# Moving a decode batch's pooling sums behind the first prompt tile, and four smaller moves with it

## The edit

The sample's four window sums on GpSimd, and the sample's gate gain, move from the prologue into the turn of tile 0, behind the mask and the queries of tile 1. The four differences on VectorE move behind tile 0's output additions. Blocks 1 to 4 of w_up are issued together in the prologue, where only block 1 was. For tiles 1 to 3 the row columns and spreads on TensorE move to just behind the numerators, and their copy on VectorE to just behind the denominators. The sample's down product goes to PSUM bank 6 in place of bank 0, and its wait for the last state update goes.

```diff
@@ TensorE, loop over the tiles
                 if t in LATE_TR:
                     xn_tr('xn', n, 128)
                     numerators(t)
+                    row_columns(t + 1)
+                    row_spread(t + 1)
                     gates(n)
                 else:
                     if n < NT:
                         gates(n)
                     fill(t, 'g')
                     numerators(t)
+                    if t + 1 < EARLY:
+                        row_columns(t + 1)
+                        row_spread(t + 1)
                 if n < NT:
                     fm('u', n)
...
                 if t + 1 < EARLY:
-                    row_columns(t + 1)
-                    row_spread(t + 1)
                     fm('q', n)
@@ TensorE, sample_down
-                te.wait_ge(S('cs_drained'), 15)
...
-                        ins = te.matmul(PS[0][:, c * 64:(c + 1) * 64], lhsT=wdn[f // 4][:, f % 4, c * 128:(c + 1) * 128],
+                        ins = te.matmul(PS[6][:, c * 64:(c + 1) * 64], lhsT=wdn[f // 4][:, f % 4, c * 128:(c + 1) * 128],
@@ VectorE, prologue
             pool_z(0)
             xnt(2)
-            ve.wait_ge(S('us_sums'), 1)
-            for g, src in enumerate((Ua4[:, 0], Ub4[:, 0], Ua4[:, 2], Ub4[:, 2])):
-                samp(stt(Zs[:, g, :]...
@@ VectorE, loop over the tiles
                 den(t)
+                if t + 1 < EARLY:
+                    columns(t + 1)
...
-                if t + 1 < EARLY:
-                    columns(t + 1)
                 cf(t)
...
                 out_add(t, 0)
                 out_add(t, 1)
+                if t == 0:
+                    ve.wait_ge(S('us_sums'), 1)
+                    for g, src in enumerate((Ua4[:, 0], Ub4[:, 0], Ua4[:, 2], Ub4[:, 2])):
+                        samp(stt(Zs[:, g, :]...
@@ GpSimd, prologue
-            up_block(1)
-            (copy and four sums of the sample)
+            for i in range(1, 5):
+                up_block(i)
             head_gains(0, 1)
             head_gains(1, 2)
-            head_gains(SAMP, 3)
@@ GpSimd, loop over the tiles
                     mask(t + 1)
                     queries(t + 1)
+                if t == 0:
+                    (copy and four sums of the sample)
+                    head_gains(SAMP, 3)
                 if t + 2 < NT:
                     head_gains(t + 2, t + 4)
...
-                if t == 0:
-                    up_block(2)
-                    up_block(3)
-                    up_block(4)
```

More of the change, by code:

```diff
@@ L1357, in dve_program @@
             xnt(2)
-            ve.wait_ge(S('us_sums'), 1)
-            U4, Ua4, Ub4 = [b[:].rearrange("p (g j) i -> p g j i", j=16) for b in (Us, Usa, Usb)]
-            for g, src in enumerate((Ua4[:, 0], Ub4[:, 0], Ua4[:, 2], Ub4[:, 2])):
-                samp(stt(Zs[:, g, :].rearrange("p (j t) -> p j t", t=4), src[:, :, 15:19], 1.0 / WIN[g], U4[:, g, :, 15:19],
-                         ALU.mult, ALU.subtract), 'zs%d' % g)
             W = colSw
@@ L1425, in dve_program @@
                 out_add(t, 1)
+                if t == 0:
+                    ve.wait_ge(S('us_sums'), 1)
+                    U4, Ua4, Ub4 = [b[:].rearrange("p (g j) i -> p g j i", j=16) for b in (Us, Usa, Usb)]
+                    for g, src in enumerate((Ua4[:, 0], Ub4[:, 0], Ua4[:, 2], Ub4[:, 2])):
+                        samp(stt(Zs[:, g, :].rearrange("p (j t) -> p j t", t=4), src[:, :, 15:19], 1.0 / WIN[g], U4[:, g, :, 15:19],
+                                 ALU.mult, ALU.subtract), 'zs%d' % g)
                 fill(t, 'out')
@@ L1458, in dve_program @@
                     ve.wait_ge(S('sd_filled'), 1)
-                    ve.tensor_copy(out=sdT[:].rearrange("p c t -> p (c t)"), in_=PS[0][:]).then_inc(S('sd_copied'), 1)
+                    ve.tensor_copy(out=sdT[:].rearrange("p c t -> p (c t)"), in_=PS[6][:]).then_inc(S('sd_copied'), 1)
                 if n >= 2 and half == 0:
@@ L1627, in pool_program @@
                     queries(t + 1)
+                if t == 0:
+                    ge.wait_ge(S('us_copy'), 1)
+                    ge.wait_ge(S('spool_in'), 16)
+                    ge.tensor_copy(out=Us[:, :, 15:19], in_=uSs[:].rearrange("p (a t) -> p a t", t=4)).then_inc(S('us_ready'), 1)
+                    ge.wait_ge(S('us_ready'), 1)
+                    tt(Usa[:, :, 1:19], Us[:, :, 1:19], Us[:, :, 0:18], ALU.add).then_inc(S('ss'), 1)
+                    tt(Usb[:, :, 3:19], Usa[:, 16:64, 3:19], Usa[:, 16:64, 1:17], ALU.add)._wait_ge(S('ss'), 1).then_inc(S('ss'), 1)
+                    tt(Usa[:, 32:64, 7:19], Usb[:, 16:48, 7:19], Usb[:, 16:48, 3:15], ALU.add)._wait_ge(S('ss'), 2).then_inc(S('ss'), 1)
+                    tt(Usb[:, 32:48, 15:19], Usa[:, 48:64, 15:19], Usa[:, 48:64, 7:11], ALU.add)._wait_ge(S('ss'), 3).then_inc(S('us_sums'), 1)
+                    head_gains(SAMP, 3)
                 if t + 2 < NT:
```

## The computation

```python
def mixer_inputs(x, norm_g, w_in, b_gate):
    p = jnp.einsum('btd,dc->btc', rmsnorm(x, norm_g), w_in)      # u | q | k | v | o | gates
    ...

def pool_mix(u_ext, pos, w_pool, pool_scale):                    # windows 2, 4, 8, 16
    ...
    for g, w in enumerate(POOL_WINDOWS):
        wsum = cs[:, POOL_CTX + 1:, sl] - cs[:, POOL_CTX + 1 - w:POOL_CTX + 1 - w + T, sl]
        outs.append(jnp.einsum('btc,cd->btd', wsum / cnt - u_tok[:, :, sl], w_pool[g]))
    ...

def block(x, pool_ctx, pos, run_mlstm, ...):
    u, q, k, v, o, ig, lf = mixer_inputs(x, norm1, w_in, b_gate)
    u_ext = jnp.concatenate([pool_ctx, u], axis=1)
    pool_out = pool_mix(u_ext, pos, w_pool, pool_scale)
    h, mstate = run_mlstm(q, k, v, ig, lf)                       # chunked matrix memory with a running maximum
    x = x + mixer_output(pool_out, h, o, head_gain, w_out, x.dtype)
    x = x + channel_mixer(x, norm2, w_up, w_down)                # square(relu(. @ w_up)) @ w_down
    return x, u_ext[:, -POOL_CTX:], mstate
```

## Baseline

| | us |
|---|---|
| median of 3 runs (826.33 to 831.09) | 828.89 |
| the profiled execution, slowest core | 825.5 |
| its span in the trace | 824.4 |
| TensorE busy | 760.3 (92%) |
| VectorE busy | 401.8 (49%) |
| ScalarE busy | 358.7 (44%) |
| GpSimd busy | 175.5 (21%) |

### Profiler output for the unedited kernel

How to read it: one execution, slowest core, us unless ns; L and a number is a source line. 1 busy time by engine, 2 the same in 40 slices (tenths; PEclk the granted TensorE clock), 3 DMA queues, 4 the chain that set the end, 5 groups by cost and what they waited for, 6 DMA issues and landing times.

```text
span 824.4 us, 19377 instructions; the slowest of 8 cores (819.3 to 824.4 us)
## 1 busy us (share of the span) xinstructions
PE 760.3 (92%) x6859; PEld 531.5 (64%) x6859; DVE 401.8 (49%) x902; ACT 358.7 (44%) x885; POOL 175.5 (21%) x228
## 2 busy tenths in 40 slices
PE   2878779999999999999999999989999999989997
PEld 2657657877877877877877777878444444464443
DVE  1555653666666766755756845633114233222212
ACT  4263665567567567567567565333001010101102
POOL 4063433133132132132131242121101010000000
PEclk9996999999999999999999999999999999989999
DMA  9998699332332332432312239989535757353411
GB/s 161 169 208 129 121 185 157 92 109 61 92 102 63 96 86 74 102 83 73 92 62 74 75 77 153 189 158 184 179 103 180 249 189 238 128 206 115 157 74 51
DMA packets 65693, 104.99 MB, mean 127 GB/s; under 512 B 23216, under 2 KB 38512, under 8 KB 63808
## 3 DMA queue, kind: packets, MB, share of 16 engines
q1 hardware_dynamic: 51344, 77.06, 29.9%
q0 software_dynamic: 13824, 26.35, 22.2%
q10 hardware_dynamic: 432, 0.35, 0.1%
HBM read 93.38 MB, written 36.70 MB: 158 GB/s over the span
## 4 chain that ended last, share of the span: by engine, by line
PE 84%; issue 5%; DVE 4%; ACT 3%; DMA 2%; POOL 1%; DVEq 0%; ACTq 0%; POOLq 0%
PE B L696 27%; PE B L374 25%; PE B L347 10%; PE B L500 7%; PE B L358 6%; DMA wk<-w_in 2%; PE B L328 1%; PE B L669 1%; PE B L381 1%; PE B L336 1%; PE B L414 1%; DVE xnT L1042 1%; ACT Dt L710 1%; PE B L660 0%; PE B L440 0%
## 5 line engine op out<-in xcount | busy, mean ns | idle before, releaser
L374 PE MATMUL B<-xn2T,wup 128*128 128x256 bf16 x2048 | 240.2, 274 | 6.4 <-ACT rr L710 3.1
L696 PE MATMUL B<-wdn,aTl 128*128 128x512 bf16 x1024 | 222.7, 379 | 0.0
L374 PEld LDWEIGHTS B<-xn2T,wup 128*128 128x128 bf16 x2048 | 197.2, 98 | 36.3 <-issue 9.9
L696 PEld LDWEIGHTS B<-wdn,aTl 128*128 128x128 bf16 x1024 | 99.5, 98 | 119.3
L1042 DVE TENSOR_TENSOR ast<-rr 128x512 bf16<-128x512 f32 x116 | 96.7, 838 | 118.1 <-ACT rr L710 109.6
L1042 DVE TENSOR_TENSOR xt<-xt,B 128x512 f32<-128x512 f32 (+1 forms) x68 | 46.6, 687 | 173.9 <-PE B L696 139.0
L710 ACT ACTIVATE rr<-B 128x512 f32<-128x512 f32 x132 | 78.2, 595 | 120.6 <-PE B L374 109.8
L710 ACT ACTIVATE junk<-xt 128x1024 bf16<-128x1024 f32 (+2 forms) x18 | 18.2, 1009 | 215.4 <-DVE xt L1042 215.4
L500 PE MATMUL B<-w_out_sb,mixT 128*128 128x512 bf16 (+1 forms) x272 | 61.6, 379 | 5.8 <-issue 2.8
L1497 POOL TENSOR_SCALAR_AFFINE_SELECT Dt<-Dt 128x512 f32<-128x512 f32 x16 | 10.5, 655 | 229.6 <-ACT Dt L710 209.9
L500 PEld LDWEIGHTS B<-w_out_sb,mixT 128*128 128x128 bf16 (+1 forms) x272 | 25.5, 98 | 40.5 <-issue 12.6
(11 more groups left out here) (232 smaller groups left out, 929.0 us busy)
## 6 DMA issues: line engine op xcount, KB each, us to landing
aTd<-ast SPq DMA_DIRECT2D x56, 256.0 KB, 2.7
aTl<-aTd SPq DMA_DIRECT2D x14, 1024.0 KB, 7.0
xt<-xp SPq DMA_DIRECT2D x16, 512.0 KB, 4.7
wup<-w_up POOLq DMA_DIRECT2D x8, 1024.0 KB, 21.4
wdn<-w_down POOLq DMA_DIRECT2D x32, 256.0 KB, 9.2
yp<-xt SPq DMA_DIRECT2D x15, 512.0 KB, 6.2
x2d<-xt SPq DMA_DIRECT2D x14, 512.0 KB, 2.9
xt<-x2d SPq DMA_DIRECT2D x14, 512.0 KB, 8.3
```

The source lines that it names most:

```text
L374: ins = te.matmul(b[:, hf * 256:(hf + 1) * 256], lhsT=wup[f // 4][:, k, (f % 4) * 128:(f % 4 + 1) * 128], rhs=xn2T[g % 2][:, k, :], start= ...
L696: ins = te.matmul(b[0:rows_, :], lhsT=av[:, f, 0:rows_], rhs=wdn[f // 4][:, f % 4, half * 512:(half + 1) * 512], start=f == 0, stop=f == 31)
```

## Expected

The prediction took TensorE to bound the kernel, hardly waiting from 160 us on. Its terms, 7.5 - 1.5 + 3 + 4.5 = 13.5 us off 828.9, gave 815.5 us, range 809.5 to 821.5, faster 0.93.

## Timing with the edit

New time over old: 0.9933, so faster.

The changed kernel takes 824.3 us (median of 12 runs) against 829.2 us for the kernel before, timed beside it. The ratio is 0.9933, with a 95% interval of 0.9912 to 0.9954: faster by 0.7%, about 5 us, where 13.5 us were forecast. (Two of the 12 runs, in which one die was disturbed, are left out of the ratio.) The profiled execution took 823.7 us, with a span of 822.7 us on its slowest core, which is now core 1.

A forecast was written before the change was run, and what follows sets the result against it.

The forecast's parts named there:

- The wait taken away: At tile 0, the sample's sums and differences leave the path in front of Pt, where TensorE waits 8.29 us: 7.5 us saved.
- The differences' return in front of tile 1's Pt: Behind tile 0's output additions, the four differences again precede a Pt that TensorE waits for: 1.5 us lost.
- the forecast had allowed 4 us: The differences behind tile 0 cost 1 us, or up to 4 us if GpSimd's gains overlap; 1.5 us counted.
- I count 3 of these 6 us: Behind tile 0's Pt wait, full clock could save 6 us of TensorE's 21; ScalarE then paces the tile, so 3 us.
- I count zero: Moved row columns delay the gates of tiles 1 and 2 a little and free the w_up banks sooner: zero us.
- What the forecast feared most: Moved sums, differences and three w_up blocks hold tile 1 up by 8 + 4.5 + 5 us; end near 834; slower 0.02.
- nothing behind it is short, so all 4.5 count: Last stage: the sample's down product no longer waits 4.5 us for the state update; the full 4.5 us is gained.

## Looking back

### Why the prediction was right in direction and wrong in size

The main cause of the measured outcome is the move of the sample's sums and differences out of the way of tile 0. Done alone in the kernel before, it took 824.2 us against 828.6 before (ratio 0.9942, 0.9921 to 0.9963), as much as the whole change (824.3 us, 0.9933, 0.9912 to 0.9954), on the slowest core; the median core's span fell by 4.9 us with this move alone and by 7.8 with the whole change. TensorE's wait for Pt, tile 0's weighted scores, fell from 8.3 to 0.9 us, as forecast. The forecast was 13.5 us and the gain 5 us: the terms for the clock behind that wait and for the down product were too big, and the slowest core gained 3.3 us less than the median one. Term by term:

- The wait taken away, 7.5 us forecast, was 7.4 us. The differences' return in front of tile 1's Pt, 1.5 us forecast, took 0.54 us; GpSimd was done with the sums before VectorE needed them (76.8 against 78.1 us on core 1). That they met none of GpSimd's products with the gains, for which the forecast had allowed 4 us, is luck: they start on core 1 as one of these ends, at 78.06 us, and the next starts at 78.54.
- The step "I count 3 of these 6 us", for what full clock would give back behind the wait, was mis-sized. It read the granted clock, 0.71 over 66 to 87 us, from the slowest core of one execution. Over 60 to 81 us that core had 0.59, as one other, but six cores had 0.76 to 0.84. Up to the end of tile 0, in front of the differences, the forecast makes 10.5 us (7.5 + 3). The slow core gained 8.8 us there, core 6, with 0.84, only 4.9 us, and the median of the cores 6.5 us. With 7.4 us of wait gone, the term came out at about 1 us lost on the median core and not 3 us gained: the clock gave back less than the new wait of 1.9 us for ScalarE took. A term read from the slowest core is no term of the kernel when that core's misfortune is its own.
- "I count zero", for the row columns moved in front of the gates of tiles 1 and 2, was not borne out. The two tiles took 51.2 us in the changed kernel and 49.4 us before. That these 1.8 us are near the 1.5 forecast for the differences is luck, since the differences took 0.54 us and the rest had no term. The moved rows make VectorE wait 1.39 us for the gates in each of the two tiles on core 6, where it had waited 0.86 us before. On that core, at full clock in both kernels from tile 1 to the end of tile 2, the two tiles took 50.4 us after and 49.0 us before, so 1.4 of the 1.8 us need no clock. With the rows put back the two tiles took 51.2 us all the same, as six cores then had a stretch at half clock in tile 2, but the kernel took 819.4 us. So the rows may have cost it more than nothing; the times' intervals overlap. The sums' move alone already made the tiles 50.9 us; there tile 2 took 27.0 us on a core at full clock and 28.6 us on one with a granted clock of 0.94. So both the rows and the clock are in it; how they divide over the cores is open. What the forecast feared most, that tile 1 is held up by some 17.5 us, didn't come: the two tiles lost 1.8 us.
- The step that "nothing behind it is short, so all 4.5 count", for the wait in front of the sample's down product, failed. The wait of 4.5 us went, but 2.8 us were gained (from 21.6 to 18.8 us between the additions around the product). It failed on both sides. The wait had cost more than 4.5 us: behind it the granted clock was half for the first 4.9 us of the product on core 2, and its 256 matmuls took 9.8 us. And something behind it was short: in the changed kernel TensorE stopped inside the product after 192 matmuls, for 2.2 to 4.7 us, until an instruction packet of 16 KB had arrived. On core 2 that packet started 6.5 us behind the product's start, and a 1 MB load is issued 0.3 us before that start, with 1.5 MB of other transfers following. With all of these held until the product was done the packet started at 2.2 us, the product took 7.64 us at full clock, and the 21.6 us became 15.0 us: 6.6 us less, of which the stop took 3.8 us back in the changed kernel. The kernel with the transfers held took 815.6 us. In the kernel before, the packet came 3.2 to 5.6 us behind the start, and at the lower clock TensorE came to its 192nd matmul so late that only one core stopped, for 1.2 us.
- The forecast had no term for the difference between cores. The median core's span fell from 823.2 to 815.4 us, by 7.8 us, but the slowest core's only from 827.5 to 823.0 us, by 4.5 us, since the slowest core stood 4.5 us above the median before and 6.6 us after (medians over 17 and 10 runs). With the rows put back it stood 4.2 us above, so the wider spread may be chance. In the profiled execution it was core 1, by one late store. In its chain of work:

```profile
495.88 28.30 DMA aTd<-ast
```

  That store of 256 KB took 28.3 us to land while w_down was loading; the stores issued on core 1 between 480 and 530 us had a median of 20.5 us, those on core 2 14.1 us. Core 1 took 114.9 us from tile 13 to the first down tile, the median core 107.4. In the kernel before, the longest landing of the 12 or 13 stores issued from 470 to 545 us was 17.4 to 20.5 us on the eight cores, in the changed kernel 17.0 to 23.1 us on the other seven. Whether such stores come later in the changed kernel in general, and why, wasn't tried and stays open.

The Trainium skill, "Runtime: NRT & Kernel Launch", section "Instruction fetch mechanics", says that an engine's instructions come in blocks of 16 KiB through a DMA queue of their own, and that crossing into a new block is mostly hidden. The packet's size agrees with the trace (16 KB). That the crossing is hidden does not hold here: in the changed kernel it cost 2.2 to 4.7 us, and with the transfers held nothing on seven cores and 1.0 us on one.

### What to carry to other kernels

Removing a wait moves what follows it closer to whatever was issued alongside; look at the DMAs that start with a product of many short matmuls, since its instructions come as DMA packets too. A wait put down to "issue" that stands at the same matmul on every core is a sign of this, and holding back transfers that aren't urgent is the test. The kernel before had the sign already, in the sample's 256 matmuls with w_up: TensorE stopped there after the 196th on all eight cores, for 1.0 to 4.8 us, and so it does in every kernel here (0.6 to 5.4 us); what delays that fetch, if it is one, wasn't tried. When the worth of a wait is counted, look also at the granted clock of the work behind it: here a wait of 4.5 us was worth 6.6. Before a term is read from the slowest core, in particular one from the granted clock, look at the same window on the other cores.

### What the runs showed of the hardware

A 16 KB instruction packet that started 6.5 us after the product's start, with 2.5 MB of transfers issued from 0.3 us before that start on, left TensorE idle for 2.9 us on core 2; with those transfers held the packet started at 2.2 us and there was no stop. The same 256 matmuls of 64 columns took 9.8 us on that core before the change, with the first 4.9 us at half the clock (0.50) behind an idle wait of 4.5 us, 10.7 us after it, with the stop and at full clock, and 7.6 us at full clock without the stop. An operation of VectorE on 64-column tiles took 1.29 us beside a busy GpSimd and 0.22 us where it started in a gap of 0.5 us in GpSimd's work.
